# Weight splits of the rotary projection moved to GpSimd, and the first loads of the output loop put behind the last stores

**Profiler page.** One profiled execution on the slowest core, in us unless ns is written; L12 is line 12 of the kernel. 1 busy time (PEld: TensorE's weight loads), 2 busy tenths in 40 slices (PEclk: granted clock), 3 DMA queues, 4 the chain that ended last, 5 costly groups with the idle time before them and its releaser, 6 DMA issues. The chain is left out here.

```text
span 2873.3 us, 36529 instructions
## 1 busy us (share of the span) xinstructions
PE 2652.2 (92%) x13817; PEld 2162.8 (75%) x13821; DVE 1810.5 (63%) x3192; ACT 1065.2 (37%) x1682; POOL 942.5 (33%) x476
## 2 busy tenths in 40 slices
PE   6997986989979999999897999999899989999999
PEld 4776773333367878878785899999899978888887
DVE  6958543111140627519844089898888967888888
ACT  3324632222232332137623224343555534333333
POOL 0011121222214331021042347887223243444442
PEclk9996997999969999989998999999999999999999
DMA  8830035999733445300222236786588899999995
GB/s 320 319 117 1 1 151 209 417 393 371 292 131 102 148 139 214 139 30 1 95 98 89 74 116 231 287 286 249 187 304 288 301 398 365 373 389 382 387 379 222
DMA packets 135610, 646.25 MB, mean 225 GB/s; under 512 B 21680, under 2 KB 22576, under 8 KB 91184
## 3 DMA queue, kind: packets, MB, share of 16 engines
q1 hardware_dynamic: 86512, 483.81, 44.8%
q0 software_dynamic: 48384, 158.38, 14.7%
q10 hardware_dynamic: 576, 2.27, 0.2%
HBM read 620.26 MB, written 75.50 MB: 242 GB/s over the span
## 5 line engine op out<-in xcount | busy, mean ns | idle before, releaser
L188 PE MATMUL psum<-h_hi,w_hi 128*128 128x384 f32 (+1 forms) x1808 | 667.7, 369 | 29.3 <-DVE h_lo L567 8.8
L190 PE MATMUL psum<-h_hi,w_lo 128*128 128x384 f32 (+1 forms) x1808 | 655.1, 362 | 0.0
L189 PE MATMUL psum<-h_lo,w_hi 128*128 128x384 f32 (+1 forms) x1808 | 654.3, 362 | 0.0
L169 POOL TENSOR_TENSOR w_lo<-ring,w_hi 128x2048 fp32r<-128x2048 f32 x46 | 215.0, 4673 | 754.0 <-ACT w_hi L162 713.7
L188 PEld LDWEIGHTS psum<-h_hi,w_hi 128*128 128x128 f32 x1808 | 343.9, 190 | 65.2 <-issue 26.0
L189 PEld LDWEIGHTS psum<-h_lo,w_hi 128*128 128x128 f32 x1808 | 344.1, 190 | 33.2 <-issue 1.9
L190 PEld LDWEIGHTS psum<-h_hi,w_lo 128*128 128x128 f32 x1808 | 343.2, 190 | 34.0
L2460 ACT ACTIVATE w_hi<-ring 128x2048 fp32r<-128x2048 f32 x127 | 242.5, 1909 | 219.8 <-PE psum L190 200.8
L188 PE MATMUL psum<-w_hi,a_hi 128*128 128x512 f32 x768 | 301.7, 393 | 11.5 <-DVE w_lo L2468 8.4
L190 PE MATMUL psum<-w_hi,a_lo 128*128 128x512 f32 x768 | 300.6, 391 | 0.0
L189 PE MATMUL psum<-w_lo,a_hi 128*128 128x512 f32 x768 | 300.5, 391 | 0.0
(11 more groups left out here) (484 smaller groups left out, 4595.6 us busy)
## 6 DMA issues: line engine op xcount, KB each, us to landing
ring<-in_weights SPq DMA_DIRECT2D x199, 1024.0 KB
w_expert_in<-in_experts_in SPq DMA_DIRECT2D x32, 2048.0 KB
hid_dram<-hid_acts SPq DMA_DIRECT2D x64, 384.0 KB
gates_dram<-block_gates SPq DMA_DIRECT2D x24, 1024.0 KB
hid_tiles<-hid_dram SPq DMA_DIRECT2D x64, 384.0 KB
gate_tiles<-gates_dram SPq DMA_DIRECT2D x15, 1536.0 KB, 12.4
o<-in_ada_later SPq DMA_DIRECT2D x16, 1024.0 KB, 6.3
w_expert_down<-in_experts_down SPq DMA_DIRECT2D x16, 1024.0 KB
```

The source lines that it names most:

```text
L169: eng.tensor_tensor(lo, slot(k, n), hi.bitcast(F32), ALU.subtract).then_inc(k.w_ready, 1)
L188: k.nc.tensor.matmul(out, hi, x_hi, start=start, stop=False)
L189: k.nc.tensor.matmul(out, hi, x_lo, start=False, stop=False)
L190: return k.nc.tensor.matmul(out, lo, x_hi, start=False, stop=stop)
```

**Timings so far.**

- time, median of 3 runs: 2871.97 us (2870.37 to 2875.04)
- the profiled execution: its time, its span: 2875.04 us, 2873.3 us
- busy over the span: TensorE, VectorE, ScalarE, GpSimd: 92%, 63%, 37%, 33%
- start of two swap products one after the other, with a chunk between them (us from the span's start): 1086.54, 1092.91
- low part of a weight tile, mean of one, on GpSimd and on VectorE: 4673 ns (L169), 2290 ns (L2468)
- busy share of the 16 DMA engines from 2322 to 2362 us: 1.01 to 1.03
- granted TensorE clock, 2338-2346, 2346-2354, 2354-2362 us: 1.00, 0.59, 0.77

**Reference program.**

```
mod = silu(c) @ w_ada + b_ada                     # six parts of width 1024
h  = modulate(rmsnorm(x), sh1, sc1);  hc = modulate(rmsnorm(ctx), sh1c, sc1c)
q, k, v, z, gl = split(h @ w_in)
q, k = axial_rope(q, rows, cols), axial_rope(k, rows, cols)
kc, vc = split(hc @ w_in[:, K and V columns])
...
# peer: 8 heads choose 16 of 128*128 experts for each token
act = gelu(einsum('td,thkd->thk', x, u_tab[idx])) * gate
out = einsum('thk,thkd->td', act, v_tab[idx])
```

**Patch.** In the query and key stage the low parts of the weight tiles go from VectorE to GpSimd, whose low parts of the context (`ctx_lo`) come behind its second and third weight tile, four each. TensorE makes each `mod_turn` one chunk earlier, and none is left behind the last swap. In the memory layer the loads of hidden batches 2 and 3 no longer stand ahead of SyncE's waits for the last stores, but in the steps 0 and 1 of the second loop, behind those waits, and that of batch 3 behind the load of the next gates too. ScalarE also waits for the last stores of hidden activations before it begins the second loop, that is before `high` of batch 1.

```diff
             @block.gpsimd
             def _(pool):
-                for c in range(KC):
-                    pool.wait_ge(ctx_high, c + 1)
-                    nc.gpsimd.tensor_tensor(k.ctx_lo[:, c], k.h_ctx[:, c], k.ctx_hi[:, c].bitcast(F32), ALU.subtract).then_inc(ctx_low, 1)
+                for i in range(KC):
+                    low_part(k, pool, first + i + 1)
+                    if 1 <= i <= 2:
+                        for c in range((i - 1) * KC // 2, i * KC // 2):
+                            pool.wait_ge(ctx_high, c + 1)
+                            nc.gpsimd.tensor_tensor(k.ctx_lo[:, c], k.h_ctx[:, c], k.ctx_hi[:, c].bitcast(F32), ALU.subtract).then_inc(
+                                ctx_low, 1)
...
                     if c >= 2:
-                        for u in range(summed(c - 4) // 2, summed(c - 3) // 2):
+                        for u in range(summed(c - 3) // 2, summed(c - 2) // 2):
                             mod_turn(k, pe, LATE_SPANS, first_unit, u, mod_bank)
                 swap(n - 1)
-                for u in range(summed(n - 4) // 2, units):
-                    mod_turn(k, pe, LATE_SPANS, first_unit, u, mod_bank)
...
                 dve.wait_ge(k.moved, 16 * k.moves)
-                dve.wait_ge(k.w_ready, split_number(first) + 1)
-                low_part(k, nc.vector, first + 1)
                 dve.wait_ge(k.rope_loaded, 32)
...
-                    if c % 2 == 1 and c < n - 1:
-                        low_part(k, nc.vector, first + c // 2 + 2)
...
             def step(b, r):
-                if 4 <= r + 2 < BATCHES:
+                if r + 2 < BATCHES:
                     sp.wait_ge(a_ready, b + 1)
                     load_hidden(b + 2, r + 2)
...
-            for b in range(2, 4):
-                sp.wait_ge(a_ready, b - 1)
-                load_hidden(b, b)
             sp.wait_ge(stored[1], 16 * QUARTERS * rounds + 1)
             for i in range(2):
                 sp.wait_ge(k.hid_stored[i], 16 + 16 * (BATCHES // 2))
...
             hidden_scalar(k, act, BATCHES - 1, BATCHES - 1, lambda: high(0, 0))
+            for i in range(2):
+                act.wait_ge(k.hid_stored[i], 16 + 16 * (BATCHES // 2))
             each_step(act, step, 4 * SLOTS)
```

**After the run.** The edit cost 0.73% of the run time.

The changed kernel takes 2895.61 us (median of 5 runs, 2889.91 to 2901.88) against 2871.97 us: a ratio of 1.0073, 95% interval 1.0052 to 1.0092, so 21 us or 0.7% slower by the ratio, and 23.6 us by the two medians. The profiled execution took 2892.9 us, its span is 2891.1 us, 17.8 us more than the 2873.3 us before.

The account below looks back on a forecast made before the run. The prediction took TensorE to bound the query and key stage, and at the seam VectorE to wait for the load of batch 2. Terms of -0.2 and +2 us gave about 2873.8 us, range 2868 to 2882 us.

Parts of the forecast that it names:

- the likeliest case: Whole kernel: time within 0.2% of before, chance 0.67, at about 2873.8 us.
- TensorE bounds the stage, so work taken from VectorE gains nothing: Query and key stage: TensorE never waits between chunks, so taking eight low parts from VectorE shortens nothing.
- GpSimd's 4.7 us fit beside the 12.7 us of two chunks, so the move costs nothing: Query and key stage: GpSimd's 4.7 us for a low part fits beside the 12.7 us of a tile's two chunks.
- The earlier turns may hold TensorE 1.4 us, once: Query and key stage: turns follow their sums by one 6.4 us chunk, so TensorE may wait some 1.4 us once.
- One turn less behind the last swap saves 0.9 us at the end of the stage: End of the query and key stage: 0.95 us of turning goes, which the next stage waits for, about -0.9 us.
- At the seam the load of batch 2 is issued some 11 us later and lands 1 to 4 us later: Between the two memory loops: this load is issued 10.8 us later but stood behind a full queue, landing 1 to 4 us later.
- Batch 3 has slack: Between the two memory loops: batch 3 can take its later load without delay; no size given.
- TensorE's idle time only moves ahead of the second batch: Between the two memory loops: 8.4 us of idling before the third batch moves ahead of the second and mostly doesn't grow.
- The seam was put at +2 us: Between the two memory loops: the later load of batch 2 adds 2 us, which TensorE's work behind passes on.
- The strongest way to slower was a late load at the seam, 2881 us: Between memory loops: load takes 12 to 14 us, third batch some 9 us later, 2881 us; slower by over 0.2%: 0.26.

**Why the prediction was wrong.**

The measured time, 2895.61 us, is far above the 2868 to 2882 us that were given, and the likeliest case (no change, 2873.8 us) was the wrong one. The kernel became 21 us slower.

**The main cause** is in the query and key stage, which grew from 133.9 to 150.8 us. While GpSimd subtracts a low part (4.7 to 5.2 us), a VectorE operation that reads two operands from SBUF stands still until the subtraction is done. A sum of 128x512 had a median of 752 ns and took up to 5042 ns (min/median/max in ns, the changed kernel):

```profile
L393 DVE SCALAR_TENSOR_TENSOR mod_acc_late<-v,cond,mod_acc_late x56: 741/752/5042, 1091.1 to 1207.6; 128x512 f32<-128x512 f32 x56
```

VectorE was freed of 18.3 us of low parts and lost 21.8 us in the sums and 6.0 us in the cosine products of the rotation. And since each turn (TensorE's products that make columns of two summed tiles) had moved one chunk closer to its sums, the late sums stopped TensorE: 9.1 us of waits in three pieces, and behind them a granted clock of 0.95 and 0.96 over the stage in place of 1.00, up to 6.7 us more. It takes both. With GpSimd's splits alone the stage grew by 2.9 us, with the earlier turns alone by 2.1 us, with both by 17.4 us (2885.6 us, 1.0048, interval 1.0035 to 1.0061). With both, but GpSimd filling the low part with zeros instead of subtracting, the stage was at 135.4 us, the sums at 760 ns and the kernel at 2873.3 us (1.0015, interval 1.0002 to 1.0029); four sums beside such fills took 3.11 us, as with nothing beside them. This is what the Trainium skill, page "SBUF — State Buffer", section "Who interferes with whom", states: a VectorE instruction with two SBUF inputs contends with a GpSimd instruction that reads SBUF, and the loser waits for the whole instruction. The trace agrees: 4.92 us for a cosine product beside a subtraction of 4.96 us, and no loss (0.69 and 0.68 us) for the two sine products that ran beside subtractions, with one operand in PSUM.

Step by step:

- *TensorE bounds the stage, so work taken from VectorE gains nothing.* Right for the kernel before. But it was the premise for looking no further.
- *GpSimd's 4.7 us fit beside the 12.7 us of two chunks, so the move costs nothing.* This step failed. It asked whether GpSimd has the time, and not what VectorE does meanwhile. The trace before had a sign of it, where GpSimd made the low parts of the context: the rotation's last addition, 0.69 us elsewhere, took 1.22 us beside them, and the sine product ahead of it 0.69 us (GpSimd, then VectorE; two cosine products took 1.23 and 1.24 us in the same way):

```profile
1100.44 2.54 POOL L1570 TENSOR_TENSOR ctx_lo<-h,ctx_hi 128x256 fp32r<-128x256 f32 x2 [4.46 <-ACT ctx_hi L1616]
...
1101.59 0.69 DVE L1635 TENSOR_TENSOR qk_with_sin<-psum,rope 128x512 f32<-128x512 f32 x1
1102.31 1.22 DVE L1636 TENSOR_TENSOR x<-h,qk_with_sin 128x512 f32<-128x512 f32 x1
```

- *The earlier turns may hold TensorE 1.4 us, once.* Right as long as VectorE keeps its pace: with the earlier turns alone it was 0.7 us, once. The two edits were added up as if they didn't touch, and 12 of the 17 us are of their meeting.
- *One turn less behind the last swap saves 0.9 us at the end of the stage.* This step failed too. The turn is gone, and from the last swap product to the next stage it is 4.04 us as before: VectorE's last rotation ended the stage in the kernel before too, until 1202.39 us, while the turn was done at 1200.84. Nothing is gained, and the turn's 0.95 us now stand in TensorE's chain ahead of the last swap.
- *At the seam the load of batch 2 is issued some 11 us later and lands 1 to 4 us later.* Right: `multiply` of batch 2 came 3.4 us later, counted from `high` of batch 0 (26.7 to 30.1 us). The load had stood in a full queue before.
- *Batch 3 has slack.* This failed: its `multiply` came 9.3 us later (33.2 to 42.5 us). Its load moved behind the 1.5 MB of the next gates, which took 15.6 us to land, and with all 16 DMA engines busy it took 16.5 us from issue to use; the load of batch 2, ahead of the gates, took 5.9 us. That the gates are what held it is read from this order; no run put it ahead of them.
- *TensorE's idle time only moves ahead of the second batch.* ScalarE's wait for the stores did move it, but it also grew, from 11.5 to 18.8 us. The seam was put at +2 us and took +6.4 us between the traces; alone it made the kernel 1.0032 (1.0014 to 1.0049) as long. With the late loads alone the trace showed +4.5 us, with ScalarE's wait besides +7.6; that the wait gives the rest is a difference between two traces, and the wait alone was not run.
- *The strongest way to slower was a late load at the seam, 2881 us.* The direction was right and the place was the smaller of the two. The seam alone did come to 2880.4 us, but by luck: batch 2 was 3.4 us late and not the 9 that this figure assumed, and batch 3, which was given slack, was 9.3 us late.

**What to carry to other kernels.**

Before an elementwise operation goes to GpSimd, look at what VectorE does beside it: if both read two operands from SBUF, count VectorE's as standing still until GpSimd's is done, and look in the trace before for operations whose maximum is far over their median. Where a change moves work to another engine and tightens a hand-over behind it, price the two together: the slack that one takes may be what hid the cost of the other. A load that moves behind a wait also moves behind whatever is queued there; count the bytes ahead of it for every buffer, not for the first alone.

**What the runs showed of the hardware.**

- A 128x512 sum with two SBUF operands on VectorE took up to 5.04 us beside a GpSimd subtraction of 4.9 to 5.2 us, against 0.75 us alone; a product with one operand in PSUM stayed at 0.69 us. Beside GpSimd's fills (1.0 us each) such sums stayed at 0.75 us, and the longest of that run, 1.23 us, stood beside a subtraction of the context. But the scaling that begins each group of sums, with one tile in SBUF, took 1.27 and 1.28 us beside two pairs of fills, against 0.48.
- TensorE's waits cost more than their length: with 4.95 us of waiting that ended at 1116.6 us, the granted clock of the stretch from 1115 to 1128 us was 0.74, between the two levels of 2.4 and 1.2 GHz. At the seam, with 14.2 us of idling that ended at 2355.8 us, the stretch from 2351 to 2359 us was granted 0.50, the lower level throughout:

```profile
1115.00:1128.00 13.00, 11.37 (x38) 9.09 (x39) 7.43 (x11) 1.48 (x2) 0.00 (x0) 0.74 0.79 312
...
2351.00:2359.00 8.00, 3.22 (x8) 2.57 (x9) 2.10 (x3) 0.84 (x1) 4.88 (x5) 0.50 0.91 330
```

- A load of 384 KB took 16.5 us from issue to use where the DMA engines were 101% busy in the mean and 1.5 MB stood ahead of it, and one issued right ahead of these 1.5 MB took 5.9 us.
